# Another order of attention heads, triangular inverses and chunk solves in a hybrid attention and RWKV-7 layer

## What was changed

The list is ordered anew between the values of the low-rank path and the output projection; the work itself is the same. The first four inverse pieces follow each other. The other six stand between the jobs of pairs 0, 1 and 2. The first two heads' logits and exponentials come ahead of `invd`, the rest of the heads behind it. There, a fixed list of steps alternates pairs 1 and 2, then 3 and 4, and is merged with the heads by weights.

```diff
+def two_pairs():
+
+    steps = [("u0", 1), ("u0", 2), ("nu", 1), ("nu", 2), ("u", 1), ("u", 2), ("kx", 1), ("tk", 3, 0), ("qg", 1), ("hy", 1)]
+    steps += [("tk", 3, 1), ("ka", 3), ("kx", 2), ("zy", 1), ("tk", 4, 0), ("zy", 2), ("tk", 4, 1), ("u0", 3), ("qg", 2), ("hy", 2)]
+    steps += [("ka", 4), ("u0", 4), ("zy", 3), ("nu", 3), ("zy", 4), ("nu", 4), ("u", 3), ("u", 4), ("kx", 3), ("qg", 3), ("hy", 3)]
+    return steps + [("kx", 4), ("zy", 5), ("zy", 6), ("qg", 4), ("hy", 4), ("zy", 7), ("zy", 8)]
...
-EARLY_ATTENTION = 24
...
-    inversion = [("inv", n) for n in range(len(INV_PIECES))] + [("invd",)]
-    pairs = stage(0) + [("bo",), ("br",)] + attention()[:4] + stage(1) + attention()[4:14] + solve(0) + turn(0) + attention()[14:EARLY_ATTENTION] + stage(2)
-    steps += merged(pairs, inversion)
-    rwkv = solve(1) + merged(turn(1) + stage(3), solve(2))
-    rwkv += merged(turn(2) + stage(4), solve(3)) + merged(turn(3), solve(4)) + turn(4)
-    return steps + merged(rwkv, attention()[EARLY_ATTENTION:])
+    pieces = [("inv", n) for n in range(len(INV_PIECES))]
+    heads = attention()
+    between = [stage(0), stage(1), [("bo",), ("br",)], solve(0) + turn(0)[:1], turn(0)[1:], stage(2)]
+    steps += pieces[:4]
+    for piece, jobs in zip(pieces[4:], between):
+        steps += jobs + [piece]
+    return steps + heads[:4] + [("invd",)] + merged(two_pairs(), heads[4:])
```

## The computation

```python
def step(S, inp):                      # one token, per head; S is 64 x 64
    r_t, w_t, k_t, v_t, av_t, bv_t = inp
    sa = jnp.einsum('bhvk,bhk->bhv', S, av_t)
    S = S * w_t[:, :, None, :] + sa[..., None] * bv_t[:, :, None, :] + v_t[..., None] * k_t[:, :, None, :]
    return S, jnp.einsum('bhvk,bhk->bhv', S, r_t)
...
mix = jnp.concatenate([ya, yb], axis=-1) @ w_out[l]
h = layer_norm(ALPHA * h + mix, ln1_g[l], ln1_b[l])
ffn = conv_ffn(h, w_ffn_up[l], conv_w[l], conv_b[l], w_ffn_down[l])
h = layer_norm(ALPHA * h + ffn, ln2_g[l], ln2_b[l])
```

## The kernel as it stood

| What | us |
| --- | --- |
| Time, median of 3 runs (418.27 to 420.39) | 418.47 |
| The profiled execution | 419.14 |
| Span of its slowest core | 417.4 |
| TensorE busy in it | 323.5 (77%) |
| VectorE busy in it | 202.9 (49%) |
| TensorE busy between 220 and 290 us of the span | 59.28 of 70 |
| Last instruction of the last state job, on VectorE | begins 293.34 |

### One profiled run, no edit

One profiled execution on the slowest core, in us unless ns is written; L12 is line 12 of the kernel. 1 busy time (PEld: TensorE's weight loads), 2 busy tenths in 40 slices (PEclk: granted clock), 3 DMA queues, 4 the chain that ended last, 5 costly groups with the idle time before them and its releaser, 6 DMA issues.

```text
span 417.4 us, 6998 instructions; the slowest of 8 cores (410.7 to 417.4 us)
## 1 busy us (share of the span) xinstructions
PE 323.5 (77%) x2881; PEld 226.2 (54%) x2881; DVE 202.9 (49%) x355; ACT 125.8 (30%) x224; POOL 92.3 (22%) x141
## 2 busy tenths in 40 slices
PE   0137986889979769926677898977985999999981
PEld 0136556389968668615465797877422333445320
DVE  2887039799966985486654224413423012032105
ACT  1572235579743203532032234512000021011000
POOL 4772503076744104783000000000001000000001
PEclk9999999799989969965556558955795999999997
DMA  7759971010300004094030000575179999999100
GB/s 192 181 148 266 241 185 50 2 39 14 101 0 2 0 11 95 10 316 181 1 116 13 2 2 3 157 300 143 61 226 323 330 336 320 334 342 383 73 0 25
DMA packets 37699, 57.67 MB, mean 138 GB/s; under 512 B 11838, under 2 KB 24275, under 8 KB 37669
## 3 DMA queue, kind: packets, MB, share of 16 engines
q1 hardware_dynamic: 37381, 56.19, 43.6%
q10 hardware_dynamic: 288, 1.05, 1.0%
HBM read 56.42 MB, written 0.80 MB: 137 GB/s over the span
## 4 chain that ended last, share of the span: by engine, by line
PE 46%; issue 29%; DVE 14%; ACT 3%; POOL 3%; DMA 3%; POOLq 0%; DVEq 0%; SPq 0%; ACTq 0%
PE slot L1482 32%; PE slot L1558 4%; PE slot L1591 3%; PE slot L1689 3%; DMA xin<-x_rows 3%; PE slot L1645 2%; POOL h_tok L694 2%; POOL mv L683 1%; PE slot L1824 1%; DVE Xi L1296 1%; DVE Ti L1294 1%; DVE Lb L1313 1%; DVE KT L1221 1%; DVE kiT L1169 1%; DVE BT L1224 1%
## 5 line engine op out<-in xcount | busy, mean ns | idle before, releaser
L683 POOL TENSOR_TENSOR mv<-mv,mhalf 128x1 f32<-128x1 f32 (+2 forms) x7 | 9.6, 1377 | 225.9 <-DVE mv L1077 225.9
L1482 PE MATMUL slot<-hT_hi,w_hi 128*128 128x264 f32 x176 | 52.6, 299 | 4.9 <-issue 2.9
L1482 PE MATMUL slot<-hT_lo,w_hi 128*128 128x264 f32 x176 | 51.3, 291 | 0.0
L1482 PE MATMUL slot<-hT_hi,w_lo 128*128 128x264 f32 x176 | 51.2, 291 | 0.0
L1482 PEld LDWEIGHTS slot<-hT_hi,w_hi 128*128 128x128 f32 x176 | 34.5, 196 | 7.5 <-issue 4.2
L1482 PEld LDWEIGHTS slot<-hT_lo,w_hi 128*128 128x128 f32 x176 | 34.6, 197 | 0.0
L1482 PEld LDWEIGHTS slot<-hT_hi,w_lo 128*128 128x128 f32 x176 | 34.5, 196 | 0.0
L480 POOL TENSOR_TENSOR w_lo<-w_raw,w_hi 128x1024 fp32r<-128x1024 f32 x10 | 24.5, 2448 | 30.4 <-ACT w_hi L807 30.3
L1515 PE MATMUL slot<-ident,h_tok 128*128 128x128 f32 (+1 forms) x32 | 7.2, 406 | 25.8 <-POOL h_tok L694 25.8
L1482 PE MATMUL slot<-diag,Pb 66*128 66x66 f32 (+2 forms) x80 | 14.7, 371 | 11.3 <-DVE diag L1322 11.3
L1447 DVE TENSOR_TENSOR tap_terms<-slot,parT 128x512 f32<-128x512 f32 (+1 forms) x6 | 3.6, 642 | 37.8 <-PE slot L1893 37.8
(11 more groups left out here) (314 smaller groups left out, 763.7 us busy)
## 6 DMA issues: line engine op xcount, KB each, us to landing
w_raw<-w_in SPq DMA_DIRECT2D x10, 512.0 KB, 6.8
raw_keys<-w_ffn_up SPq DMA_DIRECT2D x9, 512.0 KB, 9.4
raw_keys<-w_ffn_up SPq DMA_DIRECT2D x9, 384.0 KB, 12.5
raw_parts<-w_ffn_up SPq DMA_DIRECT2D x6, 512.0 KB, 19.4
raw_pairs<-w_ffn_up SPq DMA_DIRECT2D x6, 512.0 KB, 9.7
raw_parts<-w_ffn_down SPq DMA_DIRECT2D x6, 512.0 KB, 15.1
raw_pairs<-w_ffn_down SPq DMA_DIRECT2D x5, 512.0 KB, 13.4
w_win<-w_in SPq DMA_DIRECT2D x4, 512.0 KB, 5.9
```

Of the source, the lines that this page charges most:

```text
L683: pool.tensor_tensor(mv[0:r, k, 3:4], mv[0:r, k, 2:3], mhalf[0:r, :], ALU.pow).then_inc(s("rstd"), 1)
L1482: last = pe.matmul(dst, a, b, start=n == 0, stop=n == len(pairs) - 1)
```

## On the chip

Change in run time: -3.1%.

The changed kernel takes 406.8 us (median of 4 runs, 402.37 to 407.59) against 418.62 us (4 runs, 418.27 to 420.39): ratio 0.9688, 95% interval 0.9612 to 0.9763. The ratio is estimated from all the single runs, so it isn't the quotient of the two medians. The profiled execution took 406.37 us; its slowest core spans 404.7 us, against 417.4.

What follows compares the result with a forecast made beforehand. VectorE was taken to bound the inversion and TensorE the stretch behind it. First solve 18.5 us earlier less 14.5 is 4, plus 3 to 4 of idle time filled: about 7 us earlier, so 411.5 us, range 403 to 419.

Steps and rivals of the forecast that it cites:

- The bound: Inversion: VectorE held 49.3 us, about 20 for the pieces and 2.0 for the transpose; behind it TensorE sets the pace.
- The transpose near 202: End of the inversion: with VectorE's rows in the new order, transpose ends near 202, first solve about 18.5 us earlier.
- The price behind it, 14.5 us less 3 to 4: Behind the transpose: TensorE gets back moved head work, 14.5 us at half clock; 3 to 4 us of idle time filled.
- Two alternating pairs fill the gaps: Behind the transpose, 220 to 290: alternating pairs with heads between fill 3 to 4 of TensorE's 10.7 us idle.
- The weight stream moves one for one: Feed-forward part: its weight stream waits for the gate job and moves with the last state, about 7 us earlier.
- The clock, left open: TensorE's clock: denser queue may hold the fast level, worth several us more; thinner inversion stage may delay it.
- The slower side: Solves and heads block each other on TensorE, no idle recovered, fast stretch around 260 lost: 422 us; chance of slower 0.13.

## Looking back

### Why the prediction was right, and where it was off

**The cause.** The kernel became 11.8 us faster mainly because TensorE stands idle for 10 us less between the start of the inversion and the last state: 20.1 us instead of 30.1, in a stretch that shrank from 127.1 to 113.2 us (medians of the cores). The other 4 us are a shorter busy time for the same jobs. Of the three parts of the change, taking the attention heads' work out of the inversion does most alone: with it alone (inverse pieces spread, solves in the old order) the kernel took 407.5 us, ratio 0.9734. With four pieces up front and the others late alone it took 416.3 us, 0.9959; with the alternating pairs alone 409.9 us, 0.9827. Heads out and late pieces together, without alternation, took 405.0 us, 0.9683, which is all of the gain of the change (0.9688). But taking the heads out is not the only way: with the heads left inside, late pieces and alternating pairs together took 406.3 us, 0.9728. The parts overlap, because they remove the same idle time.

**The bound: right.** The forecast had VectorE held for 49.3 us by only some 22 us of inversion work, and TensorE setting the pace behind it. Measured from the copy ahead of the first inverse column to the transpose's end, VectorE was idle 15.4 of 50.2 us on the slowest core before and 2.6 of 33.5 after. Behind it TensorE was busy 66.1 of 78.9 us before and 75.5 of 82.5 after.

**The transpose near 202: the term that was mis-sized.** It ended at 198.15, and the first solve began 23.3 us earlier instead of 18.5. The forecast adds up VectorE's rows but gives the total alone. Its length, some 38 us from the copy, holds about 28 us of VectorE's work as the kernel before shows it without the moved heads (34.9 us less about 7), so it must have left some 10 us for waits. Measured were 2.6 us of idle time, of which the one named wait, for the layout of pair 2, is 0.35 us; the work itself took 30.9 us, some 3 more. In this stretch TensorE ran at a granted clock of 0.81 on that core (0.67 before), that is, more of it at the 2.4 GHz level, and it was idle for 9.6 us, so it was ahead of VectorE.

**The price behind it, 14.5 us less 3 to 4: right in size.** The forecast had the moved head work cost 14.5 us behind the transpose, less 3 to 4 us of idle time filled. From the first solve to the last state it took 82.4 us against 71.8, 10.6 more: TensorE was busy 15.8 us longer and idle 5.2 us less. So the miss at the last state (12.7 us gained, about 7 forecast) is nearly all the transpose, which came earlier than forecast.

**Two alternating pairs fill the gaps: wrong as a cause, on top of the rest.** The gaps behind the transpose did shrink, from 11.8 to 7.3 us in the median of the cores, about the size forecast. But with the old order of solves and the same new inversion stage they shrank to 6.5 us and the kernel took 405.0 us. What filled them was the stock of head work: 36 of the 40 head steps stand behind the transpose instead of 16. Alternation fills gaps where that stock is small: with the heads left inside it took them from 11.8 to 7.9 us.

**Heads inside the inversion.** The kernel before had head work, much of it on TensorE, inside the inversion, where VectorE was the busiest engine (34.9 us against TensorE's 32.0). The Trainium skill (Perfetto Trace Analysis, Optimization Strategy) says that interleaving stretches in which different engines are the busiest may improve the time. As it was done there, the measurement decides against it, since taking the heads out alone gave 0.9734. With later inverse pieces and alternating pairs the heads inside did little harm (0.9728 with them, 0.9688 without).

**The weight stream moves one for one: right.** The forecast had the loads of the feed-forward weights, which wait for the gate job, move with the last state. The last state, the first of these loads (303.14 to 290.40), the addition behind the output projection and the end of the span all came 12.7 us earlier on the slowest cores.

**The clock, left open: it rose ahead of the transpose, not behind.** In the median of the cores the granted clock of the first stretch rose from 0.67 to 0.83 and stayed at 0.67 behind it. TensorE's busy time over both fell by about 4 us (from 97 to 93, length less idle), next to 10 us of recovered idle time. Both are seen in the traces; that the higher clock made those 4 us is argued from the two numbers, not isolated. With the alternating pairs alone busy time fell by about 5 us as well, there with the clock up behind the transpose (0.67 to 0.70) and not ahead of it.

**The slower side: did not come.** The forecast gave 422 us, without a sum, if heads and solves block each other and the fast stretch around 260 us is lost. The fast stretch was indeed lost there (0.50 after, 1.00 before), but others gained it (240 to 250 us at 1.00), and the idle time behind the transpose fell.

### What to carry to other kernels

When a serial chain on one engine (here VectorE's inverse columns) gates a stage of another, list what its waits are for. Filler work placed inside the chain can cost twice: the chain's own inputs queue behind it in the other engine's order, and it is then missing behind the chain, where the gaps are. Judge an order by both stretches together, as a late transpose alone didn't make the kernel slow (it came 51.9 us after the copy in a kernel of 406.3 us). Two ways of filling the same gaps don't add up: before building the second, count the idle time that the first has left (7.3 us of 79 here). And a step that moves a wait instead of removing it (5.29 us early became 8.90 us late) gained 0.4% alone.

### What the runs showed of the hardware

The same program ran behind the transpose in 76.5 us on core 0 and in 82.5 us on core 3 of one execution, at granted clocks of 0.72 and 0.62. The cores parted about 31 us behind core 3's transpose, at the same job. Windows of core 0 and then of core 3 of the changed kernel:

```profile
220.00:225.00 5.00, 3.25 (x78) 2.95 (x74) 4.38 (x9) 1.02 (x1) 0.00 (x0) 1.00 0.02 3
225.00:230.00 5.00, 5.00 (x123) 4.70 (x122) 1.27 (x5) 3.26 (x10) 0.00 (x0) 1.00 0.02 3
```

```profile
225.00:230.00 5.00, 3.25 (x62) 2.91 (x58) 4.25 (x11) 1.02 (x1) 0.00 (x0) 0.97 0.00 0
230.00:235.00 5.00, 5.00 (x50) 4.71 (x49) 0.70 (x3) 2.00 (x5) 0.00 (x0) 0.50 0.00 0
```

Both cores had the full clock (2.4 GHz) nearly throughout 5 us with TensorE busy for 3.25 (1.00 and 0.97). Core 0 kept it in the next 5 us; core 3 fell to half (1.2 GHz). Both had the same gap of 1.75 us just before. The same jobs behind it, from the end of the gap to the end of the second group of transposed heads, took 4.7 us on core 0 and 7.8 us on core 3. Core 0, then core 3:

```profile
224.50 0.68 PE L1490 MATMUL slot<-Z,GT 64*64 64x64 f32 x16 [1.75 <-DVE Z L1391]
...
228.06 1.14 PE L1490 MATMUL slot<-diag,Pb 66*78 66x66 f32 x10
```

```profile
228.70 0.68 PE L1490 MATMUL slot<-Z,GT 64*64 64x64 f32 x16 [1.75 <-DVE Z L1391]
...
234.47 2.04 PE L1490 MATMUL slot<-diag,Pb 66*78 66x66 f32 x10
```

The Trainium skill (TensorE: Matmul & The Clock Gate, What's actually happening) says that the clock is released by recent activity and that the moment of a change varies from run to run, because the watch runs free of the kernel. These two cores of one execution agree with the second point: the same work before the gap, and another clock behind it. The spread is some us: the changed kernel's profiled cores span from 395.4 to 404.7 us, those of before from 410.7 to 417.4. So a difference of a few us between two orders can't be laid to how they suit the clock from one core of one execution.
